# Moving the split of an expert's down weights one block later on ScalarE and VectorE

## The chip, the cores and the metric

The kernel runs on one core of a Trainium2 chip. The metric is the device time of one launch in microseconds (us). TensorE (PE) multiplies and transposes, ScalarE (ACT) and VectorE (DVE) do the elementwise work, GpSimd (POOL) gathers and scatters rows by indirect DMA, and SyncE (SP) issues the weight loads. Every engine has its own instruction stream; they meet only at semaphores.

## The reference, cut to what matters

The program computes one layer of a diffusion backbone over 512 latent tokens of width 1024: neighbourhood attention, a short convolution and a gated linear attention, merged and added to the stream, and then a mixture of experts. Only the last is touched by the change. Each token picks 8 of 64 experts, and every expert applies

```
hid = silu(xb @ w_gate[e]) * (xb @ w_up[e])
acc = acc.at[tok].add((hid @ w_down[e]) * w[:, None])
```

to the rows `xb` of the tokens that picked it, with `w_gate` and `w_up` 1024 x 256 and `w_down` 256 x 1024, all fp32.

## The kernel before, in words

The (token, expert) pairs are sorted by expert into **blocks** of up to 128 rows; a block belongs to one expert. This input has 68 blocks. Blocks come in pairs, the loop runs over pairs, and the first three pairs are written out ahead of it. The first block of each pair has an even number.

Every fp32 product is made of three matmuls of rounded parts (`mm3`, lines 231 to 233): high times high, high times low, low times high. So each matrix needs a high part, made by ACT as a rounding copy, and a low part, made by DVE as original minus high part.

An expert's weights come in three **pieces** of 1 MB: piece 0 and piece 1 are the two halves of gate and up (two loads each, line 1411), piece 2 is the down matrix (line 1414). There are three places for an expert, and each has room for three pieces. A block that starts a new expert is a **fill**: its three pieces are loaded and split. For another block of the same expert nothing is loaded; the semaphores are only counted on. A table in SBUF, `blktab`, says for each block which place it fills (0 for none), how often that place was filled, and so on; an engine reads an entry into a register with `look` (line 1388), a load from SBUF by its instruction stream.

The engines run the blocks as a software pipeline. In **step** n:

- SP loads pieces 0 and 1 of block n, then piece 2 of block n-1 (`load`, with `back` 0, 0 and 1), each as soon as its place has been used up by TensorE.
- PE transposes the rows of block n (line 1803) and the hidden values of block n-2 (1813), runs gate and up of block n-1 (`gate_up`), and then the down product of block n-2 (`down`). Before the down product it waits for the low part of the split weights (`mlo_done[2]`, line 1831) and for the low part of the hidden values (`hT_lod`, line 1834).
- ACT: high part of piece 0 of block n (`hi`, line 1689); high part of the rows of n (`rows_hi`, 1709); of the hidden values of n-2 (`hidden_hi`, 1717); high part of piece 1 of n (1689); result of n-3 out of PSUM (1725, 1726); silu of n-1 (1700); high part of piece 2 of n (1689).
- DVE: low part of piece 0 of n (`lo`, 1753); of the rows of n (1771); of the hidden values of n-2 (1778); of piece 1 of n (1753); silu times up of n-1 (1764); low part of piece 2 of n (1753).

`hi` waits on ACT for the piece's load to land; `lo` waits on DVE for `hi`.

`block_of(i, u, back, k)` gives the number of the block that stands `back` blocks behind the current one, and whether there is such a block; `u` is 0 for the even block of a pair and 1 for the odd one.

Of the kernel before, what the change touches and what calls it, by code (L numbers as in the profile page):

```python
# [21 lines left out]
NE, NG, TOPG, TOPK, FF = 64, 8, 4, 8, 256  # L22
# [93 lines left out]
def build(nc, x, c, ctx, c_ctx, w_mod, b_mod, g_norm1, g_norm2, w_in, na_rpb, w_branch_na, conv_w, w_branch_sc,  # L116
# [24 lines left out]
    with es:  # L141
# [35 lines left out]
        for i, (w, _, _) in enumerate(HALVES):  # L177
            per_slot[i % NRAW] += 32 if w == "w_sh" else 16
            arrive.append(per_slot[i % NRAW])
# [1111 lines left out]
        T_EXPERT, T_NEW, T_FILLS, T_BEFORE, T_SLOT = range(5)  # L1291
        NPL = 3
# [69 lines left out]
        def steps(eng, body, last, first=0):  # L1362

            n_pairs = eng.value_load(blkint[0:1, 1:2], min_val=MINP - PEEL, max_val=MAXP - PEEL) + PEEL
            for b in range(first, 2 * PEEL):
                body(b // 2, b % 2, None)
            with eng.Fori(PEEL, MAXP) as i:
                with eng.If(i < n_pairs):  # L1370
                    for u in range(2):
                        body(i, u, None)
            for k in range(last):
                body(n_pairs, k, k)
            return n_pairs

        def block_of(i, u, back, k):


            b = i * 2 + (u - back)  # L1380
            return b, (u - back) % 2, not (isinstance(b, int) and b < 0) and (k is None or back > k)

        def some(n):

            return not isinstance(n, int) or n > 0

        def look(eng, row, b, most):
            return eng.value_load(blktab[0:1, row, DS(b, 1)], min_val=0, max_val=most)

        def sent(i, u, back):  # L1390

            return i * 16 + ((u - back) // 2) * 16
# [253 lines left out]
        with nc.Block() as block:  # L1646
# [34 lines left out]
            @block.scalar  # L1681
            def _(act):
                def hi(b, new, fills, pc):

                    for place in range(NPL):
                        with act.If(new == place + 1):
                            s = 3 * place + pc
                            act.wait_ge(wland[s], fills * (32 if pc < 2 else 16))
                            act.activation(mhi[:, s, :], wraw[:, s], ACT.Copy).then_inc(mhi_done[pc], 1)  # L1689
                    with act.If(new == 0):  # L1690
                        act.wait_ge(mhi_done[pc], b)
                        act.sem_inc(mhi_done[pc], 1)

                def silu(i, u, k):
                    b, par, there = block_of(i, u, 1, k)
                    if there:
                        act.wait_ge(gu_done, b + 1)
                        if some(b - 1):
                            act.wait_ge(mhidd, b - 1)
                        act.activation(msg[:, par, :], PS[:, par, 0:FF], ACT.Silu).then_inc(silud, 1)  # L1700

                def rows_hi(i, u, k):
                    b, par, there = block_of(i, u, 0, k)
                    if there:
                        act.wait_ge(xT_t, b + 1)
                        if some(b - 1):
                            act.wait_ge(gu_done, b - 1)
                        for h in range(2):
                            act.activation(xT_hi[:, par, 4 * h:4 * h + 4, :], PS[:, 2 + h, :], ACT.Copy).then_inc(xT_hid, 1)  # L1709

                def hidden_hi(i, u, k):
                    b, par, there = block_of(i, u, 2, k)
                    if there:
                        act.wait_ge(hT_t, b + 1)
                        if some(b - 1):
                            act.wait_ge(dn_done, b - 1)
                        act.activation(hT2_hi[:, par], PS[:, par, 0:2 * P], ACT.Copy).then_inc(hT_hid, 1)

                def result(i, u, k):
                    b, par, there = block_of(i, u, 3, k)  # L1720
                    if there:
                        act.wait_ge(dn_done, b + 1)
                        if some(b - 1):
                            act.wait_ge(y_out[par], sent(i, u, 3))
                        act.activation(ysb[:, par, 0:512], PS[:, 4 + 2 * par, :], ACT.Copy)
                        act.activation(ysb[:, par, 512:], PS[:, 5 + 2 * par, :], ACT.Copy).then_inc(y_a, 1)  # L1726

                def body(i, u, k):
                    b, par, there = block_of(i, u, 0, k)
                    if there:  # L1730
                        new, fills = look(act, T_NEW, b, NPL), look(act, T_FILLS, b, NE)
                        if isinstance(b, int) and b == 1:
                            act.wait_ge(x1_out, 16)
                        hi(b, new, fills, 0)
                    rows_hi(i, u, k)
                    hidden_hi(i, u, k)
                    if there:
                        hi(b, new, fills, 1)
                    result(i, u, k)
                    silu(i, u, k)  # L1740
                    if there:
                        hi(b, new, fills, 2)
                steps(act, body, 3)

            @block.vector
            def _(dve):
                def lo(b, new, pc):

                    for place in range(NPL):
                        with dve.If(new == place + 1):  # L1750
                            s = 3 * place + pc
                            dve.wait_ge(mhi_done[pc], b + 1)
                            dve.tensor_tensor(mlo[:, s, :], wraw[:, s, :], mhi[:, s, :].bitcast(F), ALU.subtract).then_inc(mlo_done[pc], 1)  # L1753
                    with dve.If(new == 0):
                        dve.wait_ge(mlo_done[pc], b)
                        dve.sem_inc(mlo_done[pc], 1)

                def hidden(i, u, k):
                    b, par, there = block_of(i, u, 1, k)
                    if there:  # L1760
                        dve.wait_ge(silud, b + 1)
                        if some(b - 1):
                            dve.wait_ge(hT_t, b - 1)
                        dve.tensor_tensor(mhid[:, par, :], PS[:, par, FF:], msg[:, par, :], ALU.mult).then_inc(mhidd, 1)

                def rows_lo(i, u, k):
                    b, par, there = block_of(i, u, 0, k)
                    if there:
                        for h in range(2):
                            dve.wait_ge(xT_hid, b * 2 + (h + 1))  # L1770
                            dve.tensor_tensor(xT_lo[:, par, 4 * h:4 * h + 4, :], PS[:, 2 + h, :],  # L1771
                                              xT_hi[:, par, 4 * h:4 * h + 4, :].bitcast(F), ALU.subtract).then_inc(xT_lod, 1)

                def hidden_lo(i, u, k):
                    b, par, there = block_of(i, u, 2, k)
                    if there:
                        dve.wait_ge(hT_hid, b + 1)
                        dve.tensor_tensor(hT2_lo[:, par], PS[:, par, 0:2 * P], hT2_hi[:, par].bitcast(F), ALU.subtract).then_inc(hT_lod, 1)

                def body(i, u, k):  # L1780
                    b, par, there = block_of(i, u, 0, k)
                    if there:
                        new = look(dve, T_NEW, b, NPL)
                        lo(b, new, 0)
                    rows_lo(i, u, k)
                    hidden_lo(i, u, k)
                    if there:
                        lo(b, new, 1)
                    hidden(i, u, k)
                    if there:  # L1790
                        lo(b, new, 2)
                steps(dve, body, 3)

            @block.tensor
# [235 lines left out]
```

## Time and profile before

| | us |
|---|---|
| median of 3 runs | 1851.2 (1850.39 to 1858.97) |
| the profiled execution, its own time | 1856.28 |
| its span, first to last instruction | 1854.4 |
| expert stage: transposes of block 3 to those of block 67 | 1104.03 to 1750.59 |
| PE busy over the span | 1630.8 (88%) |
| DVE busy over the span | 1007.2 (54%) |
| ACT busy over the span | 814.8 (44%) |
| POOL busy over the span | 346.9 (19%) |

The expert stage takes 646.56 us of the span, in 64 steps, and PE is the busiest engine in it. Busy shares over the span mix it with the stages before it, so the prediction reads the stage by itself: the starts of PE's transposes (line 1803) mark the steps, and the length of a step over that of an unhindered one is what the stage loses there.

### The profile page before, as it was taken

To read this page: it belongs to the slowest core of one execution; us is meant where nothing else is said; L and a number is where in the kernel's file an instruction comes from. 1 tells how busy PE (TensorE), PEld (TensorE's weight loads), DVE (VectorE), ACT (ScalarE), POOL (GpSimd) and SP (SyncE) were. 2 spreads that over 40 slices of the span, in tenths; PEclk is the share of its full clock that TensorE was granted. 3 is DMA by queue.
4 is the path that set the end of the run, shared out by engine and by line. 5 is a ranking of instruction groups with operands and counts; after the bars stand their busy time and mean duration, and the time that the engine had idled before them with its cause. 6 is when DMAs were issued, how large, how long until landed. Compare 5 with 4: busy or idle time off the path is not lost. (4 is left out here: it accounts for less than half of the span.)

```text
span 1854.4 us, 29924 instructions
## 1 busy us (share of the span) xinstructions
PE 1630.8 (88%) x7670; PEld 1304.1 (70%) x7671; DVE 1007.2 (54%) x1224; ACT 814.8 (44%) x1076; POOL 346.9 (19%) x320
## 2 busy tenths in 40 slices
PE   4898999977888989999886879999999999999955
PEld 1786888853566867888665768877877877788732
DVE  2527862223664252333336676677676677667637
ACT  3415641134443222222213146677666677667600
POOL 1000000000000000000001024454444443354320
PEclk8898999987889989999987889999999999999978
DMA  9221121114323213322151368798788898768547
GB/s 342 86 69 30 31 59 56 61 51 137 104 84 117 91 46 99 106 92 91 69 193 54 114 216 281 246 332 291 276 307 279 286 332 312 282 239 303 196 156 330
DMA packets 119319, 317.29 MB, mean 171 GB/s; under 512 B 39590, under 2 KB 41902, under 8 KB 110544
## 3 DMA queue, kind: packets, MB, share of 16 engines
q1 hardware_dynamic: 99024, 281.00, 43.8%
q0 software_dynamic: 20224, 35.37, 5.4%
q8 instruction: 40, 0.66, 0.1%
q14 instruction: 31, 0.25, 0.0%
HBM read 312.09 MB, written 42.91 MB: 191 GB/s over the span
## 5 line engine op out<-in xcount | busy, mean ns | idle before, releaser
L1753 DVE TENSOR_TENSOR mlo<-wraw,mhi 128x2048 fp32r<-128x2048 f32 x156 | 355.4, 2288 | 139.0 <-ACT mhi L1689 138.7
L1689 ACT ACTIVATE mhi<-wraw 128x2048 fp32r<-128x2048 f32 x156 | 298.2, 1920 | 114.5 <-issue 69.1
L226 DVE TENSOR_TENSOR wlo<-raw,whi 128x2048 fp32r<-128x2048 f32 x51 | 116.6, 2291 | 310.3 <-ACT whi L218 310.3
L218 ACT ACTIVATE whi<-raw 128x2048 fp32r<-128x2048 f32 x51 | 97.5, 1913 | 371.2 <-PE PS L233 368.1
L231 PE MATMUL PS<-mhi,xT_hi 128*128 x544 | 220.1, 405 | 0.0
L233 PE MATMUL PS<-mlo,xT_hi 128*128 x544 | 213.9, 393 | 0.0
L232 PE MATMUL PS<-mhi,xT_lo 128*128 x544 | 212.8, 391 | 0.0
L1670 POOL DMA_INDIRECT y_dram<-ysb,slotcur x68 | 121.4, 1785 | 327.1 <-ACT ysb L1726 319.6
L231 PE MATMUL PS<-hT_hi,whi 128*128 128x512 f32 x416 | 165.2, 397 | 13.9 <-PEq L1024 6.1
L232 PE MATMUL PS<-hT_hi,wlo 128*128 128x512 f32 x416 | 164.2, 395 | 0.0
L233 PE MATMUL PS<-hT_lo,whi 128*128 128x512 f32 x416 | 164.0, 394 | 0.0
L231 PE MATMUL PS<-mhi,hT_hi 128*128 x272 | 112.1, 412 | 28.5 <-ACT ysb L1726 26.4
L1427 POOL DMA_INDIRECT xg<-h_dram,idxcur x68 | 113.9, 1675 | 58.2 <-POOL idxcur L1424 57.4
L233 PEld LDWEIGHTS PS<-mlo,xT_hi 128*128 128x128 f32 x544 | 102.8, 189 | 22.9
L232 PEld LDWEIGHTS PS<-mhi,xT_lo 128*128 128x128 f32 x544 | 103.3, 190 | 19.9
L231 PEld LDWEIGHTS PS<-mhi,xT_hi 128*128 128x128 f32 x544 | 103.7, 191 | 19.1
L233 PE MATMUL PS<-mlo,hT_hi 128*128 x272 | 110.4, 406 | 0.0
L232 PE MATMUL PS<-mhi,hT_lo 128*128 x272 | 110.1, 405 | 0.0
L231 PEld LDWEIGHTS PS<-hT_hi,whi 128*128 128x128 f32 x416 | 79.7, 192 | 31.9 <-DVE wlo L226 6.5
L1771 DVE TENSOR_TENSOR xT_lo<-PS,xT_hi 128x512 fp32r<-128x512 f32 x136 | 87.2, 682 | 10.2 <-ACT xT_hi L1709 5.2
L233 PEld LDWEIGHTS PS<-hT_lo,whi 128*128 128x128 f32 x416 | 79.5, 191 | 16.9
L232 PEld LDWEIGHTS PS<-hT_hi,wlo 128*128 128x128 f32 x416 | 79.8, 192 | 16.4
(357 smaller groups left out, 2958.7 us busy)
## 6 DMA issues: line engine op xcount, KB each, us to landing
wraw<-in_w_exp_gate_dram SPq DMA_DIRECT2D x104, 512.0 KB, 4.5
wraw<-in_w_exp_up_dram SPq DMA_DIRECT2D x104, 512.0 KB, 5.9
wraw<-in_w_exp_down_dram SPq DMA_DIRECT2D x52, 1024.0 KB, 5.9
raw<-in_w_in_dram SPq DMA_DIRECT2D x36, 1024.0 KB, 5.0
wmr<-in_w_mod_dram SPq DMA_DIRECT2D x32, 512.0 KB, 4.4
yb<-y_dram SPq DMA_DIRECT2D x8, 2048.0 KB, 29.2
wm<-in_w_mod_dram SPq DMA_DIRECT2D x8, 1024.0 KB, 14.4
raw<-in_w_branch_gla_dram SPq DMA_DIRECT2D x4, 1024.0 KB, 4.9
```

The source lines that it names most:

```text
L218: act.activation(whi[:, i % NSPLIT], raw[:, i % NRAW], ACT.Copy).then_inc(hi_done, 1)
L226: dve.tensor_tensor(wlo[:, i % NSPLIT], raw[:, i % NRAW], whi[:, i % NSPLIT].bitcast(F), ALU.subtract)\
L231: pe.matmul(o, ahi, bhi, start=start, stop=False)
L232: pe.matmul(o, alo, bhi, start=False, stop=False)
L233: return pe.matmul(o, ahi, blo, start=False, stop=stop)
L1427: pool.indirect_dma_start(xg[:, par, :], None, h2_dram, bass.IndirectOffsetOnAxis(ap=idxcur[:, par:par + 1], axis=0), bounds_check=SEQ - 1 ...
L1670: pool.indirect_dma_start(y_dram, bass.IndirectOffsetOnAxis(ap=slotcur[:, par:par + 1], axis=0), ysb[:, par, :], None, bounds_check=SEQ * ...
L1689: act.activation(mhi[:, s, :], wraw[:, s], ACT.Copy).then_inc(mhi_done[pc], 1)
L1753: dve.tensor_tensor(mlo[:, s, :], wraw[:, s, :], mhi[:, s, :].bitcast(F), ALU.subtract).then_inc(mlo_done[pc], 1)
L1771: dve.tensor_tensor(xT_lo[:, par, 4 * h:4 * h + 4, :], PS[:, 2 + h, :], xT_hi[:, par, 4 * h:4 * h + 4, :].bitcast(F), ALU.subtract).then_i ...
```

## The change

The high and low parts of piece 2 are made one step later. In step n ACT and DVE now finish with piece 2 of block n-1, not of block n. SP's loads, their order, and TensorE's program are not touched. Since the last piece of a step now belongs to another block than the first two, its table entries are needed as well: in an odd step they are kept in registers from the even one, in an even step of the loop (and of the written-out pairs) they are read again.

```
+                def news(i, u, back, k):
+                    b, par, there = block_of(i, u, back, k)
+                    return (b, look(act, T_NEW, b, NPL), look(act, T_FILLS, b, NE)) if there else None
+
                 def body(i, u, k):
-                    b, par, there = block_of(i, u, 0, k)
-                    if there:
-                        new, fills = look(act, T_NEW, b, NPL), look(act, T_FILLS, b, NE)
-                        if isinstance(b, int) and b == 1:
+
+                    before = last[0] if u and k is None else news(i, u, 1, k)
+                    now = last[0] = news(i, u, 0, k)
+                    if now:
+                        if isinstance(now[0], int) and now[0] == 1:
                             act.wait_ge(x1_out, 16)
-                        hi(b, new, fills, 0)
+                        hi(*now, 0)
                     rows_hi(i, u, k)
                     hidden_hi(i, u, k)
-                    if there:
-                        hi(b, new, fills, 1)
+                    if now:
+                        hi(*now, 1)
                     result(i, u, k)
                     silu(i, u, k)
-                    if there:
-                        hi(b, new, fills, 2)
+                    if before:
+                        hi(*before, 2)
                 steps(act, body, 3)
...
+                def news(i, u, back, k):
+                    b, par, there = block_of(i, u, back, k)
+                    return (b, look(dve, T_NEW, b, NPL)) if there else None
+
                 def body(i, u, k):
-                    b, par, there = block_of(i, u, 0, k)
-                    if there:
-                        new = look(dve, T_NEW, b, NPL)
-                        lo(b, new, 0)
+                    before = last[0] if u and k is None else news(i, u, 1, k)
+                    now = last[0] = news(i, u, 0, k)
+                    if now:
+                        lo(*now, 0)
                     rows_lo(i, u, k)
                     hidden_lo(i, u, k)
-                    if there:
-                        lo(b, new, 1)
+                    if now:
+                        lo(*now, 1)
                     hidden(i, u, k)
-                    if there:
-                        lo(b, new, 2)
+                    if before:
+                        lo(*before, 2)
                 steps(dve, body, 3)
```

How this stands in ACT's instruction stream: at the end of block 0, the first of the written-out blocks, the branches and copies of piece 2 are gone (one of the three places is shown; line numbers are those of the kernel before where the two agree).

```order
 L1690 COMPARE_AND_BRANCH
 L1690 UNCONDITIONAL_BRANCH
-L1686 COMPARE_AND_BRANCH
-L1688 REGISTER_ALU
-L1689 ACTIVATE mhi<-wraw 128x2048
-L1686 UNCONDITIONAL_BRANCH
...
-L1690 COMPARE_AND_BRANCH
-L1690 UNCONDITIONAL_BRANCH
 L1388 TENSOR_LOAD blktab
```

They come back at the end of the next block; in the loop the same rows stand at the same place and work on the block before.

At the head of the loop, ahead of an even block, ACT reads `blktab` (TENSOR_LOAD, with register instructions around it) four times where it read twice.

```order
 L1370 COMPARE_AND_BRANCH
 L1388 ISA
+L1388 TENSOR_LOAD blktab
+L1388 ISA x3
+L1388 TENSOR_LOAD blktab
+L1388 ISA x3
 L1388 TENSOR_LOAD blktab
 L1388 ISA x3
```

Both new reads stand between the last piece of the odd step and piece 0 of the even one. DVE has one more read at the same place.

## Rows read from the trace of the kernel before

**Rows 1.** The page: DVE's splits (count, busy us, mean ns), POOL's gathers (one a block).

```profile
L1753 DVE TENSOR_TENSOR mlo<-wraw,mhi 128x2048 fp32r<-128x2048 f32 x156 | 355.4, 2288 | 139.0 <-ACT mhi L1689 138.7
...
L1427 POOL DMA_INDIRECT xg<-h_dram,idxcur x68 | 113.9, 1675 | 58.2 <-POOL idxcur L1424 57.4
```

**Rows 2.** Waits of PE and ACT, 1104.03 to 1750.59: total us, times, longest.

```profile
PE PS L231 <- ACT ysb L1726: 26.4, 13, 3.5
...
ACT mhi L1689 <- DMA wraw<-in_w_exp_down_dram: 44.5, 22, 4.3
```

**Rows 3.** Busy us by stretch (steps 13-21, 26-32, 42-52, 64-66), then clock, DMA share, GB/s.

```profile
1197.57:1293.70 96.13, 89.37 (x415) 73.26 (x414) 75.55 (x63) 73.28 (x81) 44.63 (x35) 0.95 0.84 295
...
1331.03:1404.20 73.17, 66.82 (x323) 54.70 (x322) 54.31 (x47) 51.63 (x60) 34.81 (x28) 1.00 0.86 299
...
1489.87:1614.15 124.28, 111.38 (x508) 90.22 (x507) 90.62 (x75) 86.55 (x98) 50.27 (x46) 0.95 0.88 311
...
1717.66:1750.59 32.93, 30.25 (x139) 24.73 (x139) 26.61 (x22) 26.29 (x28) 14.45 (x11) 0.95 0.71 245
```

**Rows 4.** PE in time order: transposes that open steps 33 and 34.

```profile
1404.20 1.04 PE L1803 MATMUL PS<-ident,xg 128*128 128x128 f32 x8
...
1413.53 1.04 PE L1803 MATMUL PS<-ident,xg 128*128 128x128 f32 x8
```

**Rows 5.** ACT in time order, end of step 15 and start of step 16.

```profile
1227.36 1.92 ACT L1689 ACTIVATE mhi<-wraw 128x2048 fp32r<-128x2048 f32 x1 [3.88 <-DMA wraw<-in_w_exp_down_dram]
1229.64 1.92 ACT L1689 ACTIVATE mhi<-wraw 128x2048 fp32r<-128x2048 f32 x1 [0.36 <-issue]
```

**Rows 6.** DVE in time order, step 16: low part of the hidden values.

```profile
1235.00 0.41 DVE L1778 TENSOR_TENSOR hT_lo<-PS,hT_hi 128x256 fp32r<-128x256 f32 x1
```

**Rows 7.** PE in time order, step 16: first matmul of the down product.

```profile
1235.67 0.49 PE L231 MATMUL PS<-mhi,hT_hi 128*128 x1 [2.87 <-ACT ysb L1726]
```

**Rows 8.** ACT's table reads, 1247.9 to 1249.4: ns min/median/max, first and last start.

```profile
L1388 ACTq TENSOR_LOAD <-blktab x2: 278/278/278, 1248.2 to 1248.8; - x2
```

**Rows 9.** ACT's place branches, 1222.9 to 1227.9: ns, first and last start.

```profile
L1686 ACTq COMPARE_BRANCH  x3: 40/45/45, 1223.1 to 1227.4; - x3
```

**Rows 10.** ACT in time order, end of step 17 and start of step 18.

```profile
1246.90 0.38 ACT L1700 ACTIVATE msg<-PS 128x256 f32<-128x256 f32 x1 [1.59 <-PE PS L233]
1247.39 1.92 ACT L1689 ACTIVATE mhi<-wraw 128x2048 fp32r<-128x2048 f32 x1
1249.66 1.92 ACT L1689 ACTIVATE mhi<-wraw 128x2048 fp32r<-128x2048 f32 x1 [0.35 <-issue]
```

**Rows 11.** DVE in time order, step 18: low part of the hidden values.

```profile
1255.02 0.41 DVE L1778 TENSOR_TENSOR hT_lo<-PS,hT_hi 128x256 fp32r<-128x256 f32 x1
```

**Rows 12.** PE in time order, step 18: first transposes, first down matmul.

```profile
1249.43 0.82 PE L1803 MATMUL PS<-ident,xg 128*128 128x128 f32 x6
...
1256.03 0.39 PE L231 MATMUL PS<-mhi,hT_hi 128*128 x1
```

**Rows 13.** Two stretches of 10 us, columns as in rows 3.

```profile
1540.00:1550.00 10.00, 7.05 (x21) 5.17 (x20) 8.52 (x8) 8.41 (x10) 3.83 (x3) 0.69 0.92 319
1560.00:1570.00 10.00, 8.94 (x44) 7.15 (x42) 8.65 (x7) 7.64 (x10) 1.85 (x1) 1.00 0.90 324
```

**Rows 14.** SP in time order: loads of down matrices, blocks 41 and 50 (and 51).

```profile
1483.43 0.34 SPq L1414 DMA_DIRECT2D wraw<-in_w_exp_down_dram  x1
...
1584.28 8.15 SPq L1414 DMA_DIRECT2D wraw<-in_w_exp_down_dram  x2
```

**Rows 15.** SP's waits, 1466 to 1584.

```profile
SPq L1406 <- PE PS L233: 1.3, 1, 1.3
```

**Rows 16.** ACT in time order, end of step 50.

```profile
1591.93 1.92 ACT L1689 ACTIVATE mhi<-wraw 128x2048 fp32r<-128x2048 f32 x1 [2.91 <-DMA wraw<-in_w_exp_down_dram]
```

**Rows 17.** PE in time order: transposes that open steps 51 and 52.

```profile
1591.69 1.04 PE L1803 MATMUL PS<-ident,xg 128*128 128x128 f32 x8
...
1604.41 0.84 PE L1803 MATMUL PS<-ident,xg 128*128 128x128 f32 x3
```

More of the change, by code:

```diff
@@ L1726, in result @@
                         act.activation(ysb[:, par, 512:], PS[:, 5 + 2 * par, :], ACT.Copy).then_inc(y_a, 1)
+                last = [None]
+                def news(i, u, back, k):
+                    b, par, there = block_of(i, u, back, k)
+                    return (b, look(act, T_NEW, b, NPL), look(act, T_FILLS, b, NE)) if there else None
                 def body(i, u, k):
-                    b, par, there = block_of(i, u, 0, k)
-                    if there:
-                        new, fills = look(act, T_NEW, b, NPL), look(act, T_FILLS, b, NE)
-                        if isinstance(b, int) and b == 1:
+                    before = last[0] if u and k is None else news(i, u, 1, k)
+                    now = last[0] = news(i, u, 0, k)
+                    if now:
+                        if isinstance(now[0], int) and now[0] == 1:
                             act.wait_ge(x1_out, 16)
-                        hi(b, new, fills, 0)
+                        hi(*now, 0)
                     rows_hi(i, u, k)
                     hidden_hi(i, u, k)
-                    if there:
-                        hi(b, new, fills, 1)
+                    if now:
+                        hi(*now, 1)
                     result(i, u, k)
                     silu(i, u, k)
-                    if there:
-                        hi(b, new, fills, 2)
+                    if before:
+                        hi(*before, 2)
                 steps(act, body, 3)
@@ L1778, in hidden_lo @@
                         dve.tensor_tensor(hT2_lo[:, par], PS[:, par, 0:2 * P], hT2_hi[:, par].bitcast(F), ALU.subtract).then_inc(hT_lod, 1)
+                last = [None]
+                def news(i, u, back, k):
+                    b, par, there = block_of(i, u, back, k)
+                    return (b, look(dve, T_NEW, b, NPL)) if there else None
                 def body(i, u, k):
-                    b, par, there = block_of(i, u, 0, k)
-                    if there:
-                        new = look(dve, T_NEW, b, NPL)
-                        lo(b, new, 0)
+                    before = last[0] if u and k is None else news(i, u, 1, k)
+                    now = last[0] = news(i, u, 0, k)
+                    if now:
+                        lo(*now, 0)
                     rows_lo(i, u, k)
                     hidden_lo(i, u, k)
-                    if there:
-                        lo(b, new, 1)
+                    if now:
+                        lo(*now, 1)
                     hidden(i, u, k)
-                    if there:
-                        lo(b, new, 2)
+                    if before:
+                        lo(*before, 2)
                 steps(dve, body, 3)
```

## The prediction

> **What bounds the kernel now.** I read the page first for the shape of the program, then the busy time by stretch, then PE's waits, then the engines in time order around one such wait. Only the expert stage can change. It works through 68 blocks; DVE splits 156 pieces in it, three for each of 52 fills [rows 1]; the written-out blocks and the last ones have no stall of the kind below, so I count from step 3 on.
>
> An unhindered step is the distance between two openings of PE with nothing between them: 1413.53 - 1404.20 = 9.33 us [rows 4]. Four stretches, in which fills follow each other, are longer than their steps would be at 9.33 [rows 3]: steps 13 to 21, 96.13 - 9 x 9.33 = 12.16; steps 26 to 32, 73.17 - 7 x 9.33 = 7.86; steps 42 to 52, 124.28 - 11 x 9.33 = 21.65; steps 64 to 66, 32.93 - 3 x 9.33 = 4.94. Together 46.6 us: what there is to be had.
>
> Why they are long: PE waits ahead of the down product, 26.4 us in 13 waits [rows 2]; the rest is the lower clock after the longer ones (0.95 in three of the stretches [rows 3]) and short waits. The list names ACT's result copy as releaser, but that is only the last thing that ended. In step 16 DVE ends the low part of the hidden values at 1235.00 + 0.41 = 1235.41 [rows 6] and PE starts 0.26 later, after a gap of 2.87 [rows 7]. Those values were late since DVE and ACT were late: ACT had waited 3.88 us for the down matrix of block 15, and came to piece 0 of block 16 at 1229.64 only [rows 5]. In the stage ACT waits 44.5 us, 22 times, for down matrices and nothing of note for gate and up [rows 2], because SP loads the down matrix of block n behind gate and up of block n+1, while ACT wants it ahead of them.
>
> **Part 1: the wait is taken out of the way.** The high part of a down matrix now comes a step later than it lands at best, and stands behind work whose loads went out before it. So the order in which ACT wants pieces becomes the order in which SP sends them. In the stretches of 9, 7 and 3 steps I expect the stalls to go whole: 12.16 + 7.86 + 4.94 = 24.96 us. The lateness that has to be covered there is at most the 4.3 us of the longest wait [rows 2], and the move gives ACT some 9 us: in an unhindered fill step the down piece starts 0.49 us behind the silu, 1247.39 against 1246.90 [rows 10], and now does so one step of 9.33 later.
>
> **Part 2: the long stretch gives back only a part.** From 1466 to 1584 SP waited 1.3 us in all [rows 15]: it issues without rest, and that is its pace, not the places' or TensorE's. From the down load of block 41 to that of block 50 are nine fills in 1584.28 - 1483.43 = 100.85 us, 11.2 each [rows 14], against a step of 9.33. SP's program is not changed, so in a row of eleven fills its loads fall behind by 1.9 us a step and take up the slack that the change gives. At the end of the row: the down matrix of block 50 was there at 1591.93 [rows 16]. It is wanted, behind the silu of step 51, 7.29 us into that step (step 18 opens at 1249.43 [rows 12], so step 17 at 1240.10, and the down piece starts at 1247.39 [rows 10]). So step 51 can open at 1591.93 - 7.29 = 1584.6, where it opened at 1591.69 [rows 17]: 7.1 earlier. Step 51 itself took 1604.41 - 1591.69 = 12.72 [rows 17], 3.4 over 9.33, and that goes too, since what it waited for is now early: 10.5. With what the clock still cost in step 52 I take 11 of the 21.65, and as bounds 7 (the first term alone) and 21.65.
>
> **Part 3: what is added.** DVE and ACT do the same copies as before. New are reads of the table ahead of every even step: two on ACT, one on DVE. Two reads that follow each other start 0.6 us apart [rows 8] (the load takes 278 ns, the register instructions around it the rest), so ACT's stream grows by 1.2 us there. Does this hide behind a copy? The stream runs ahead of the engine, but not beyond an instruction that still waits: while ACT waited for block 15's down matrix, two of the three place branches ran at 1223.1 and after, and the third at 1227.4, when the copy had begun [rows 5, 9]. So everything behind the silu has to fit behind its start. In step 17 to 18 it did not fit even before: piece 2 ends at 1247.39 + 1.92 = 1249.31 and piece 0 starts at 1249.66, with 0.35 us for which nothing but the stream is to blame [rows 10]. With two reads more that gap is 1.55, and piece 0, the rows and the hidden values are later by 1.2.
>
> Is there cover for it? In step 18 the hidden values' low part ends at 1255.02 + 0.41 = 1255.43 [rows 11]; with the 0.26 of above PE could go at 1255.69, and it went at 1256.03 for its own sake [rows 12]. The cover is 0.34, and 1.2 - 0.34 = 0.86, say 0.9 us, is a new wait of PE in each even step that is a fill. ACT's copies of piece 0 fall in 20 such steps between 3 and 66; 15 of them lie outside the long stretch (8, 10, 14, 16, 18, 20, 26, 30, 32, 34, 38, 56, 62, 64, 66), and inside it SP's pace covers them. 15 x 0.9 = 13.5 us. Bounds: 0 if the reads hide after all, and for the other end the clock, below. DVE's extra read is hidden: its stream has the 1.92 us of ACT's copy of piece 0 to run in, while DVE waits for it.
>
> The page "Perfetto Trace Analysis" of the Trainium skill says in its section "DVE / Act Engine Instruction (TENSOR_ADD, Activation, etc)" that an instruction is pushed into a wait queue and the sequencer is then free for the next one. By that rule the reads would run while the silu still waits, nothing would be added, and the sum would be lower by the 13.5. The branch at 1227.4 does not agree [rows 9], and I go by the row.
>
> **What the move does to PE's wait for the down weights.** Their low part is now made at the end of step n+1 and used near the end of step n+2. High part from 7.29 to 9.21 of its step, low part 2.29 long [rows 1] to about 11.5, which is 2.2 of the next step; PE wants it at 1256.03 - 1249.43 = 6.60 [rows 12]. 4.4 us are left. No cost, and none in SP's places, which are freed by PE as before. In the last steps every engine first runs out its loop; I put nothing there.
>
> **The sum.** -24.96 - 11 + 13.5 = -22.5 us. The profiled execution took 1856.28, so 1833.8; of it 1854.4 is its span, and nothing around the span changes. Its own time is 5.1 above the median of the three runs, 1851.2, and the same 22.5 off that is 1828.7. I forecast 1829.
>
> **The rivals.**
> (a) The reads run while the silu waits and cost nothing: 1851.2 - 36 = 1815. Against it stand the branch that came with the copy [rows 9] and the 0.35 us that did not hide before [rows 10]; for it, that I know the price of two reads from one pair only. It is what the skill's rule above gives. Chance 0.15.
> (b) The wait moves to gate and up. Piece 0 of the next block is what ACT wants first; if it lands no sooner than the down matrix did, rows of fills keep SP's pace. Then the 9 steps of the first stretch, at 96.13 / 9 = 10.7 each, keep their length, and the long one keeps 11 x 1.9 = 20.6 of its loss; 7.86 + 4.94 + 1 are gained, and 11 even steps outside these pay 0.9 each: -13.8 + 9.9 = -4, 1847. Against: the loads of piece 0 and 1 go out ahead of the down matrix, and ACT has no listed wait for them. Chance 0.20.
> (c) Slower: the new waits in even steps pull the clock down. TensorE's granted clock was 0.69 over 10 us in which it was busy 7.05 [rows 13], 3.1 us lost; with the 0.9 that is 4 us a step, 15 x 4 - 36 = +24, 1875. It decides from 36 / 15 = 2.4 us a step on. Against: in the ten us from 1560 PE also stood for 1.06 us, and was granted the full 2.4 GHz [rows 13]. Chance 0.12. [...]
> (d) Nothing happens, the late hidden values having another cause than the down wait. Rows 5 to 7 speak against it. Chance 0.03.
>
> **The numbers.** My forecast, with its own range of 1820 to 1838, has the remaining 0.50. A difference of 0.5%, 9.3 us, is about what a measurement of this kernel can tell from none. Faster by more: 0.50 + 0.15 and a little of (b), 0.67; within: 0.21; slower: 0.12. The range goes from a little below (a), 1812, to 1853, which takes in (b) and (d) and leaves out (c) and the far end of (a).
>
> **What would show it.** In the profile after: ACT's waits for down matrices near 0 outside the long row of fills, and some waits in it, now partly for gate or up; the stretches with steps 13 to 21, 26 to 32 and 64 to 66 shorter; even fill steps of about 10.2 us and odd ones of 9.3 to 9.4; ACT's gap ahead of piece 0 of even steps 1.5 us; TensorE's clock at 1.00 there. I am wrong if even fill steps stay at 9.33 (a), if rows of fills still take 10.7 us a step with ACT waiting for gate and up (b), or if the clock of the quiet stretches falls below 1.00 (c).

## The result, and the profile after

The changed kernel took 1847.4 us (median of 20 runs, 1840.33 to 1855.13), the kernel before, on the same chip, 1856.9 us (20 runs): a ratio of 0.9955, 95% interval 0.9942 to 0.9969, or 8.4 us less. The direction was as forecast, the size was not: 22.5 us had been forecast. The profiled execution took 1844.82 us, its span 1843.0; from the transposes of block 3 to those of block 67 it is 1102.61 to 1739.79, 637.18 us where it was 646.56. So 9.4 of the 11.4 us by which the span is shorter lie in the expert stage.

PE's waits in the stage (total us, times, longest), to be held against [rows 2]; `issue` means that the profile names nothing that PE waited for, and some lines were moved by the edit (1803 is 1816 now, 1753 is 1760):

```profile
PE PS L1816 <- DMA xg<-h_dram,idxcur: 16.6, 10, 3.5
PE PS L231 <- ACT ysb L1726: 7.9, 13, 1.1
PE PS L1816 <- issue: 1.1, 6, 0.2
```

The wait ahead of the down product fell from 26.4 us to 7.9, and is nowhere over 1.1. The first line is the surprise: ten waits for gathered rows ahead of the transposes. In the kernel before there were two:

```profile
PE PS L1803 <- DMA xg<-h_dram,idxcur: 1.4, 2, 1.2
```

The four stretches after, columns as in [rows 3]:

```profile
1198.21:1294.25 96.04, 87.24 (x415) 71.68 (x414) 77.05 (x63) 71.34 (x80) 45.17 (x35) 0.98 0.87 301
1332.01:1402.78 70.77, 66.53 (x322) 54.97 (x323) 51.49 (x46) 51.38 (x60) 32.81 (x28) 1.00 0.88 307
1489.31:1601.35 112.04, 106.51 (x507) 87.39 (x507) 88.54 (x75) 86.56 (x98) 64.55 (x46) 0.98 0.92 327
1708.91:1739.79 30.88, 30.52 (x139) 24.95 (x140) 24.36 (x22) 24.18 (x27) 12.83 (x11) 0.94 0.72 256
```

Only the long row gained much: 124.28 - 112.04 = 12.2. The other three, from which 24.96 us were to go, gained 0.1, 2.4 and 2.1. ACT has no listed wait for a down matrix any more, against 44.5 us [rows 2], so the move did what it was made for. What the even steps pay is seen at the start of step 16, first ACT's copies, then its table reads there, then PE's down product in step 18:

```profile
1225.51 1.92 ACT L1689 ACTIVATE mhi<-wraw 128x2048 fp32r<-128x2048 f32 x1
1228.85 1.91 ACT L1689 ACTIVATE mhi<-wraw 128x2048 fp32r<-128x2048 f32 x1 [1.42 <-issue]
```
```profile
L1388 ACTq TENSOR_LOAD <-blktab x4: 275/280/287, 1226.3 to 1228.2; - x4
```
```profile
1258.99 0.49 PE L231 MATMUL PS<-mhi,hT_hi 128*128 x1 [0.58 <-ACT ysb L1726]
```

Four reads follow the start of piece 2's copy, and piece 0 starts 1.42 us after its end, where it was 0.36 [rows 5] and 0.35 [rows 10]: 1.1 more, 1.2 forecast. PE waits 0.58 ahead of the down product of step 18, and the step takes 10.31 us.

**The new wait, followed back.** PE at the opening of step 16, then POOL and DVE ahead of it:

```profile
1231.16 1.96 PE L1816 MATMUL PS<-ident,xg 128*128 128x128 f32 x8 [3.45 <-DMA xg<-h_dram,idxcur]
```
```profile
1216.15 2.04 POOL L1670 DMA_INDIRECT y_dram<-ysb,slotcur  x1 [6.80 <-ACT ysb L1726]
1218.19 1.69 POOL L1424 COPY idxcur<-tokidx 128x1 uint32 x1
1220.73 2.22 POOL L1427 DMA_INDIRECT xg<-h_dram,idxcur  x1 [0.85 <-POOL idxcur L1424]
```
```profile
1217.56 4.49 DVE L1760 TENSOR_TENSOR mlo<-wraw,mhi 128x2048 fp32r<-128x2048 f32 x2
```

The same place in the kernel before, POOL and then DVE:

```profile
1214.12 2.04 POOL L1670 DMA_INDIRECT y_dram<-ysb,slotcur  x1 [2.54 <-ACT ysb L1726]
1216.15 0.20 POOL L1424 COPY idxcur<-tokidx 128x1 uint32 x1
1217.20 2.40 POOL L1427 DMA_INDIRECT xg<-h_dram,idxcur  x1 [0.85 <-POOL idxcur L1424]
```
```profile
1216.40 4.49 DVE L1753 TENSOR_TENSOR mlo<-wraw,mhi 128x2048 fp32r<-128x2048 f32 x2 [0.80 <-ACT mhi L1689]
```

In POOL's program the gather of block 16 stands behind the scatter of block 11, and that waits for ACT's result copy. Then POOL copies one column of row numbers (0.20 us undisturbed) and issues the gather (1.03). Before, the copy fell into DVE's gap of 0.80, in which DVE waited for ACT. Now DVE goes into the two splits at the turn of the step without a gap; the copy, begun inside the first, takes 1.69 and ends with it, and the gather, issued inside the second, takes 2.22. Step 15 opened at 1218.23: the issue ends 4.7 us into it, where it ended 1219.60 - 1216.29 = 3.3 into it before, and the rows come too late. The transfer was a slow one as well: PE could start 10.4 us after the issue began, where the median gather lands after 6.6. After such a wait the clock sometimes falls too; step 16 (us, busy PE to POOL, clock):

```profile
1231.16:1242.19 11.03, 11.03 (x47) 9.42 (x47) 6.52 (x7) 6.38 (x8) 2.79 (x4) 0.85 0.86 298
```

### The profile page after: what moved, and what is told of

It is laid out like the page before. It is cut to its first block and busy times, and to the rows that moved or that the text cites. A ratio compares the mean times of both kernels' runs of the same rounds, so it can differ in the third digit from the quotient of the medians.

```text
span 1843.0 us, 30278 instructions
## 1 busy us (share of the span) xinstructions
PE 1622.0 (88%) x7670; PEld 1297.7 (70%) x7671; DVE 1007.2 (55%) x1224; ACT 814.4 (44%) x1076; POOL 341.0 (19%) x320
## 5 line engine op out<-in xcount | busy, mean ns | idle before, releaser
L231 PE MATMUL PS<-mhi,hT_hi 128*128 x272 | 108.1, 397 | 9.2 <-ACT ysb L1726 7.9
L233 PE MATMUL PS<-mlo,hT_hi 128*128 x272 | 106.4, 391 | 0.0
L232 PE MATMUL PS<-mhi,hT_lo 128*128 x272 | 106.0, 390 | 0.0
L1816 PE MATMUL PS<-ident,xg 128*128 128x128 f32 x544 | 76.7, 286 | 28.4 <-DMA xg<-h_dram,idxcur 16.6
L1816 PEld LDWEIGHTS PS<-ident,xg 128*128 128x128 f32 x544 | 70.9, 192 | 41.2 <-issue 37.7
```

The costliest lines, as they stand in the source:

```text
L231: pe.matmul(o, ahi, bhi, start=start, stop=False)
L232: pe.matmul(o, alo, bhi, start=False, stop=False)
L233: return pe.matmul(o, ahi, blo, start=False, stop=stop)
L1816: mm = pe.transpose(PS[:, 2 + c // 4, (c % 4) * P:(c % 4 + 1) * P], xg[:, par, c:D:KD], ident[:, :])
```

## The experiments

All are told against the kernel before, run beside them on the same chip. "Stage" is the time from the opening of step 3 to that of step 67 in the profiled execution.

| run | ratio, 95% interval | us | stage |
|---|---|---|---|
| the change | 0.9955 (0.9942 to 0.9969) | -8.4 | 637.2 |
| 1 ACT's reads later | 0.9882 (0.9862 to 0.9902) | -21.9 | 628.0 |
| 2 gather earlier | 0.9865 (0.9842 to 0.9887) | -25.0 | 623.7 |
| 3 both | 0.9818 (0.9800 to 0.9835) | -33.8 | 612.7 |
| 4 before, gather earlier | 1.0010 (0.9995 to 1.0026) | +1.9 | 645.8 |
| 5 index copy earlier | 0.9899 (0.9858 to 0.9941) | -18.8 | 624.2 |
| 6 reads later, index copy earlier | 0.9823 (0.9786 to 0.9860) | -32.9 | 616.2 |
| 7 gather earlier, two reads more | 1.0057 (1.0032 to 1.0081) | +10.6 | 658.2 |
| 8 DVE alone | 1.0004 (0.9979 to 1.0028) | +0.7 | 643.9 |
| 9 halved splits | 0.9944 (0.9931 to 0.9957) | -10.4 | 631.8 |
| 10 as 3, halved splits | 0.9873 (0.9857 to 0.9889) | -23.5 | 623.5 |
| 11 as 10, PE's read later | 0.9784 (0.9756 to 0.9811) | -40.1 | 611.5 |
| 12 as 3, PE's read later | 0.9790 (0.9764 to 0.9817) | -39.0 | 609.4 |

### Runs 1 to 4: the reads and the gather, each alone

Run 1, in ACT's body (the reads for the step's own block stay ahead of piece 0):

```diff
-                    before = last[0] if u and k is None else news(i, u, 1, k)
+                    before = last[0]
                     now = last[0] = news(i, u, 0, k)
...
                         hi(*now, 1)
+                    if not (u and k is None):
+                        before = news(i, u, 1, k)
                     result(i, u, k)
```

> The changed kernel, with ACT's two reads of the table for the block before moved from the head of an even step to the place behind the copy of piece 1, where they can run while that copy runs. Theory 1 (the reads did all the harm: they make ACT late in even fill steps, PE waits ahead of the down product for that, and the result copy, the scatter and the gather queued behind it on POOL come late, so that PE waits for gathered rows at the end of the next odd step): both kinds of wait go, 14.7 us of excess in even fill steps outside steps 42 to 52 and 15.0 us in odd ones, so about 8.4 + 29.7 = 38 us below the kernel before, 32 to 40; waits of PE for gathered rows back to about 1.4 us in all. Theory 2 (gathers land late because weights now stream without a pause): only the even steps gain, 8.4 + 14.7 = 23 us below the kernel before, and PE's 16.6 us of waits for gathered rows stay.

Measured: 21.9 us below (18 to 26). PE's waits:

```profile
PE PS L1818 <- DMA xg<-h_dram,idxcur: 14.7, 9, 4.0
...
PE PS L231 <- ACT ysb L1726: 0.4, 2, 0.3
```

The waits ahead of the down product are all but gone, the waits for rows are not. **Theory 1 falls in its second half**: the reads make the even steps long, but without them the gathers are late all the same. The time is the one that theory 2 gave; runs 5 and 6 come back to it.

Run 2, in POOL's body: the scatter's own issue, with its wait for ACT (`scatter`, now of block n-5), stands one block later in the program, behind the next gather; only the copy of its row numbers (`slots`, of block n-4) stays.

```diff
-                    scatter(i, u, k)
-                n_pairs = steps(pool, body, 4)
+                    scatter(i, u, k)
+                    slots(i, u, k)
+                n_pairs = steps(pool, body, 5)
```

> The changed kernel, with POOL's order turned: the gather of block n+1 goes ahead of the scatter of block n-4, whose wait for ACT's result it no longer shares; so it can go out almost a step earlier. The reads stay. Theory 1: PE's waits for gathered rows go (16.6 us to under 2), the even fill steps keep their 10.3 to 10.7 us; 8.4 + 15.0 = 23 us below the kernel before. Theory 2: the same, as a step more is enough for a slower transfer. Theory 3 (the wait for rows only stands where some other lateness would stand): PE waits the same time somewhere else, 8 to 12 us below the kernel before.

Measured: 25.0 us below (21 to 29), and no wait for rows is left. Of their 16.6 us, 8.5 came back ahead of the down product (16.4 in place of 7.9), but theory 3, by which all of them would have, falls. The list begins with:

```profile
PE PS L231 <- ACT ysb L1732: 16.4, 17, 1.5
```

> Both: reads behind piece 1 and the gather ahead of the scatter. Theory 1: the gather has nothing left to give once the reads are out of the way, so the same as with the reads moved alone, 38 us below the kernel before (32 to 40). Theory 2: both parts add up, 23 + 15 = 38 us below, but 15 us below the kernel with the reads moved alone.

Run 3 measured 33.8 us below (31 to 37), against 38 expected, and 12 below run 1, to which theory 1 put it equal. PE's longest entry in the list of waits, and the four stretches:

```profile
PE PS L231 <- DVE hT_lo L1793: 3.2, 6, 0.9
```
```profile
1195.42:1281.77 86.35, 85.19 (x415) 70.24 (x414) 75.68 (x63) 71.65 (x80) 51.88 (x36) 1.00 0.88 314
1320.05:1386.30 66.25, 66.18 (x323) 55.00 (x324) 51.98 (x46) 51.21 (x60) 34.44 (x28) 1.00 0.92 325
1471.62:1580.12 108.50, 105.09 (x506) 86.03 (x507) 88.81 (x75) 86.54 (x98) 62.16 (x44) 1.00 0.95 335
1684.63:1713.76 29.13, 28.61 (x139) 23.53 (x139) 26.13 (x22) 24.43 (x27) 14.61 (x9) 1.00 0.79 274
```

With both obstacles out of the way the three shorter stretches give 9.8 + 6.9 + 3.8 = 20.5 us of the 24.96 that were to go, the long one 15.8.

> The kernel before with POOL's order turned alone, a control. PE waited 1.4 us in all for gathered rows there, so all theories: within 2 us of the kernel before. If it gains over 5 us, the gathers were a bound already and the change did not make them one.

Run 4: no gain, as expected (1.9 us above, interval -1 to +5). In the kernel before the gathers came in time as they were; with the change some no longer did.

### Runs 5 and 6: is the gather issued late, or slowly carried?

By theory 2 the transfers themselves had become slow. From issue to landing (last number, median us) a gather takes about as long before as after. (The line of the kernel before has this time for its odd blocks only; reckoned over all 63 from their landings it is 6.5 there.)

```profile
xg<-h_dram,idxcur POOLq DMA_INDIRECT x63, 6.4
```
```profile
xg<-h_dram,idxcur POOLq DMA_INDIRECT x63, 6.6
```

The median does not settle it, though: the seven gathers that are named below took 8.2 to 10.3 us in the changed kernel.

In run 5 the order scatter, gather stays; only the copy of the row numbers (`index`) is taken out of `gather` and goes ahead of the scatter. The scatter of block n-5 stands in `body` of block n here, ahead of the gather of block n, which is the order as it was:

```diff
-                    if not (isinstance(i, int) and i == 0):
+                    later = not (isinstance(i, int) and i == 0)
+                    if later:
+                        index(pool, i, u, k)
+                    scatter(i, u, k)
+                    if later:
                         gather(pool, i, u, k)
-                    scatter(i, u, k)
...
+                    slots(i, u, k)
```

> The changed kernel, with the copy of the index column taken out from between POOL's scatter and its gather and put ahead of the scatter; the gather still follows the scatter that waits for ACT's result. In the changed kernel the late gathers (those of the blocks 16, 20, 22, 32, 44, 48, 64) begin 2.5 us into the step and end their issue at 4.7, as copy and gather each run into a split of DVE; they land 6 to 8 us later. Theory 4 (the issue is late): it ends 1 to 2.7 us sooner, PE's 16.6 us of waits for rows fall to 3 to 7, and the kernel is about 20 us below the kernel before (17 to 22). Theory 2 (the transfer is slow whenever it starts, since weights fill the DMA engines): the waits stay over 10 us, 8 to 13 below.

Measured: 18.8 us below (11 to 26). POOL at the same place, with step 15 opening at 1218.78, and PE's waits:

```profile
1216.72 2.03 POOL L1683 DMA_INDIRECT y_dram<-ysb,slotcur  x1 [6.67 <-ACT ysb L1743]
1219.06 2.23 POOL L1434 DMA_INDIRECT xg<-h_dram,idxcur  x1 [0.31 <-issue]
```
```profile
PE PS L231 <- ACT ysb L1743: 15.5, 17, 1.8
...
PE PS L1833 <- DMA xg<-h_dram,idxcur: 0.5, 1, 0.5
```

The issue ends 2.5 us into the step in place of 4.7, and the waits for rows fall from 16.6 to 0.5: **theory 4 holds, and theory 2, by which over 10 us would have stayed, falls**. The seven gathers still took 6.0 to 9.2 us, and PE waited nowhere over 0.5 for them. The transfer has a part in the size all the same. In the changed kernel eleven gathers end their issue 4.7 us or more into the step; the seven that took 8.2 to 10.3 us cost 1.6 to 3.5 us of wait each, the four that took 6.4 to 7.2 cost 0 to 0.8. The late issue takes the slack away, and a slow transfer then shows. Why those seven took long stays open.

> The same early index copy with ACT's reads moved behind piece 1. With the reads moved alone, PE's waits for rows stayed at 14.7 us and the kernel was 22 us below the kernel before; with the gather a step earlier as well, 36. Theory 4: waits for rows under 6 us, 31 to 35 below. Theory 2: waits over 10 us, 20 to 25 below.

Measured: 32.9 us below (26 to 40), waits for rows 0.7 us: what run 3 gained, by another way.

### Run 7: the price of the reads

The kernel of run 2, with two reads more in ACT's body:

```diff
                     before = last[0] if u and k is None else news(i, u, 1, k)
+                    if not u and k is None:
+                        news(i, u, 1, k)
                     now = last[0] = news(i, u, 0, k)
```

> The price of the reads by itself: the kernel with the gather a step earlier, with two more reads of the table by ACT ahead of every even step of the loop, whose values are not used (four extra reads then, where the change has two and the kernel with both parts none). Two reads cost 24.3 against 35.8 us there, 11.5 us for 20 even fill steps. By the stream's arithmetic (1.2 us of stream for two reads, the cover of 0.34 us a step already used up) the next two cost 15 to 24 us: the kernel ends up 0 to 9 us below the kernel before. In proportion to the first two: 13 below. If the reads hide and something else made the 11.5: 24 below, as without them.

Measured: 10.6 us above the kernel before, 36 above run 2, where 15 to 24 was the most that was expected. The even steps show why: step 10, in which PE stood for 1.90 us, and step 18, in which it stood for 1.70, each as a window:

```profile
1166.62:1179.71 13.09, 11.19 (x47) 8.81 (x46) 10.50 (x8) 8.12 (x9) 5.52 (x4) 0.87 0.74 248
1251.20:1262.52 11.32, 9.62 (x48) 7.80 (x47) 8.93 (x8) 8.90 (x10) 3.94 (x4) 1.00 0.88 310
```

Step 18 took 10.32 in run 2, so two reads cost 1.0 us there, near the 1.2 of the stream's arithmetic. In step 10 the granted clock was 0.87 as well, and PE needed 11.19 us for the same work in place of 9.62. The reads do not hide, and in such steps (eight in the stage) their wait is paid a second time in clock.

### Run 8: DVE's half alone

ACT's body is that of the kernel before, DVE's that of the changed one.

> Half of the change: DVE makes the low part of the down piece one step later, ACT the high part in the same step as before. If ACT's wait for the down matrix, with the next step's rows and hidden values queued behind it, is what made PE wait (the prediction's account): ACT's waits for down matrices stay (44.5 us before), PE's stalls too, within 6 us of the kernel before. If DVE's wait was what counted: about 20 us below, as DVE no longer stands behind it.

Measured: no difference (0.9979 to 1.0028). PE's wait ahead of the down product is 28.2 us, ACT's for down matrices 51.7:

```profile
PE PS L231 <- ACT ysb L1726: 28.2, 21, 2.7
```
```profile
ACT mhi L1689 <- DMA wraw<-in_w_exp_down_dram: 51.7, 25, 3.5
```

So DVE's half alone gives nothing; it was ACT's wait, with rows and hidden values queued behind it, that held PE. ACT's half alone was not run.

### Runs 9 to 12: how POOL is held up, and what came instead

```diff
-   dve.tensor_tensor(mlo[:, s, :], wraw[:, s, :], mhi[:, s, :].bitcast(F), ALU.subtract).then_inc(mlo_done[pc], 1)
+   for h in (slice(0, 1024), slice(1024, 2048)):
+       ins = dve.tensor_tensor(mlo[:, s, h], wraw[:, s, h], mhi[:, s, h].bitcast(F), ALU.subtract)
+   ins.then_inc(mlo_done[pc], 1)
```

> The changed kernel with each of DVE's splits (128x2048, 2.29 us) made as two instructions of 128x1024; nothing else is touched. In the changed kernel POOL's index copy and gather issue take their short time (0.20 and 1.03 us) unless a split runs, and end about when the split ends. Theory 4 in its sharper form (one running split holds POOL up until that instruction ends): POOL now gets its turn at the boundary between the halves, the late gathers end their issue some 1.2 us sooner (about 3.5 us into the step in place of 4.7), PE's 16.6 us of waits for rows fall to 5 to 9, and the kernel is 13 to 18 us below the kernel before. Rival (POOL is held up as long as DVE is at work on splits, whatever their cut, or the overlap is chance): waits for rows stay over 12 us, 5 to 10 below.

Measured: 10.4 us below (8 to 13), short of the 13 to 18 of theory 4. Yet its mechanism shows. POOL's scatters, gathers and index copies in the stage (busy us, mean ns), of the changed kernel and then of run 9:

```profile
L1670 POOL DMA_INDIRECT y_dram<-ysb,slotcur x64 | 118.7, 1855 | 297.3 <-ACT ysb L1726 291.3 <-issue 5.0 <-POOL slotcur L1665 1.0
L1427 POOL DMA_INDIRECT xg<-h_dram,idxcur x63 | 107.0, 1699 | 53.7 <-POOL idxcur L1424 52.8 <-DMA y_dram<-ysb,slotcur 0.9
L1424 POOL COPY idxcur<-tokidx 128x1 uint32 (+1 forms) x63 | 36.4, 577 | 0.0
```
```profile
L1670 POOL DMA_INDIRECT y_dram<-ysb,slotcur x64 | 76.5, 1196 | 393.4 <-ACT ysb L1726 386.4 <-issue 7.0
L1427 POOL DMA_INDIRECT xg<-h_dram,idxcur x63 | 74.7, 1186 | 53.7 <-POOL idxcur L1424 53.7
L1424 POOL COPY idxcur<-tokidx 128x1 uint32 (+1 forms) x63 | 16.6, 264 | 0.0
```

The seven late gathers end their issue 1.5 to 1.8 us into the step, and no wait for rows is listed. But a wait of PE at the same place, of which the profile names no cause, rose from 1.1 us to 7.7, and in run 10 from 1.7 to 10.7:

```profile
PE PS L1818 <- issue: 7.7, 13, 1.2
```

> The kernel with the reads behind piece 1 and the gather ahead of the scatter, with the halved splits as well. There no wait for rows is left that they could take away: 33 to 38 us below the kernel before, like without them (36). If the second instruction of each split costs the step something, less far below.

Measured: 23.5 us below (21 to 27): 10 worse than run 3, so halving costs something of its own.

```profile
PE PS L1826 <- issue: 10.7, 18, 1.2
```

PE reads the table twice ahead of an even step. In run 10 17 of its reads took over 0.5 us, where 0.31 is usual, and 14 of them stand right ahead of a step that PE opened late. One took 1.275 us at 1322.2; DVE's and SP's reads of the same moment were slow too, and the three ended within some 0.2 us of each other (1323.4 to 1323.6):

```profile
L1388 DVEq TENSOR_LOAD <-blktab x2: 308/766/1225, 1321.5 to 1322.2; - x2
```
```profile
L1388 SPq TENSOR_LOAD <-blktab x1: 964/964/964, 1322.7 to 1322.7; - x1
```

So one of PE's two reads was moved to where its stream runs ahead of the matmuls:

```diff
-                    before = last_slot[0] if u and k is None else slot_of(i, u, 2, k)
+                    before = last_slot[0]
                     slot = last_slot[0] = slot_of(i, u, 1, k)
...
                     gate_up(i, u, k, slot, 0)
+                    if not (u and k is None):
+                        before = slot_of(i, u, 2, k)
                     gate_up(i, u, k, slot, 1)
```

> In both kernels with halved splits PE waits for nothing that the profile names ahead of the transposes that open even steps, 10.7 us in 18 waits where the reads and the gather were moved too; its own table reads there take over 0.5 us in 17 cases (0.31 otherwise). This kernel is that one with one of PE's two reads ahead of an even step moved to between the two halves of gate and up, where PE's stream is ahead of the matmuls. If the slow reads are the wait: 10.7 us fall to under 4, and the kernel is 32 to 37 us below the kernel before, where it was 24. If the wait is another: still 9 to 12 us of it, 22 to 26 below.

Measured: 40.1 us below (35 to 45), more than the 32 to 37 expected; the wait of 10.7 us is off the list, which now begins with:

```profile
PE PS L231 <- DVE hT_lo L1795: 6.2, 8, 1.9
```

> The best kernel so far (ACT's reads behind piece 1, the gather ahead of the scatter, splits whole) with PE's read moved in the same way. Its waits of this kind were 1.7 us: 0 to 2 us better than that one, so 34 to 38 us below the kernel before.

Measured: 39.0 us below (34 to 44). Runs 11 and 12 can't be told apart; either is the best version found, some 2% under the kernel before and 31 us under the change as it was made. Why PE's reads are so often slow stays open. The halves are not the whole reason: run 12, with whole splits, also has 17 reads over 0.5 us, but all of them begin within 2 us of the opening of an even step, where PE's stream is ahead and none is followed by a late opening.

## Why the prediction was wrong in size

**The step that failed** is in Part 1: "In the stretches of 9, 7 and 3 steps I expect the stalls to go whole." The stalls ahead of the down product did go, but the stretches got only 4.5 us shorter, where 24.96 less 0.9 in each of their 9 even fill steps would be 16.9. What took their place was PE's wait for gathered rows: 16.6 us in the stage, 9.2 of them in these three stretches, where steps 16 and 64 also lost 1.7 us each at a clock of 0.85. This wait is in no term of the sum and in no rival: the rivals looked at gate and up, at the reads and at the clock, and POOL's queue was not followed at all. With it taken away (run 2) the kernel is 25.0 us below the kernel before, where 22.5 were forecast, so this one missing term is about the size of the miss. That run 2 comes so near the forecast is in part luck, as two terms were off in opposite ways: the three stretches gained 13.2 us there and not 16.9, the long one 15.0 and not 11.

The kernel before had it in the open. PE's list there holds two waits for rows, and step 36 opens with the longer one, 1.15 us, behind a copy and an issue of POOL that were held up just as in step 15 after:

```profile
1433.48 0.71 PE L1803 MATMUL PS<-ident,xg 128*128 128x128 f32 x4 [1.15 <-DMA xg<-h_dram,idxcur]
```
```profile
1422.58 2.35 POOL L1424 COPY idxcur<-tokidx 128x1 uint32 x1
1425.78 2.24 POOL L1427 DMA_INDIRECT xg<-h_dram,idxcur  x1 [0.85 <-POOL idxcur L1424]
```

Elsewhere POOL came through by what the change takes away, as two places show: in step 15 in the gap in which DVE waited for ACT; and where PE stalled in an even step (step 20, 15.68 us long) the scatter was out early, and the gather of block 22 began at 1282.93, 1.4 us ahead of the opening of step 21.

**Where the delay came from.** The prediction asked of DVE's moved work only whether DVE has time for it. It has; but a copy or an issue that POOL begins while a split runs does not end before the split does. Counted over the stage of the changed kernel, all 24 of POOL's copies of row numbers (for gathers and scatters) that begin inside a split end some 0.04 us after it, and none that meets no split takes over 0.21. The Trainium skill states this on the page "SBUF — State Buffer": in "Who interferes with whom", that a VectorE instruction with two SBUF inputs contends with a GpSimd instruction that reads SBUF, and in "Terms", that the loser is blocked for the full instruction. The trace agrees for the copy, 1.69 us where 0.20 is usual, and run 9 shows that the hold ends with the instruction, as halves of 1.22 us cut the mean copy from 577 to 264 ns. The issue of the gather was held too, 2.22 us where 1.03 is usual; all 78 issues of gathers and scatters that begin inside a split end some 0.9 us after it.

**Part 2** (the long row gives back 11 of 21.65): 12.2 measured, but partly by luck. The row had waits for rows in it that Part 2 did not know (2.5 and 1.6 us, at the opening of steps 44 and 48); with both obstacles gone, in run 3, it gave back 15.8. That it does not give back all fits the bound that Part 2 puts on it, the loads: the DMA share of the row is 0.95 in run 3. SP's pace was not fixed at 11.2 us a fill, though: from the down load of block 41 to that of block 50 it was (1579.62 - 1482.30) / 9 = 10.8 after, and 10.8 again in run 3.

**Part 3** (13.5 us for the reads): right in kind and near in size. 1.1 us of stream where 1.2 were reckoned, PE waits 0.58 in step 18 where 0.9 were. Three pairs differ only in where ACT's two reads stand: the change and run 1, runs 2 and 3, runs 5 and 6. By their ratios the reads cost 13.5, 8.8 and 14.1 us, by their stages 9.2, 11.0 and 8.1. In the changed kernel some of this price is hidden: where PE has just waited for rows, it hardly waits again ahead of the down product (step 32: 0.0 us of idle PE, and 1.38 in run 2, both at a clock of 1.00). That is most of the difference between the 7.9 us of such waits there and the 16.4 in run 2. By the rule of the Trainium skill's page "Perfetto Trace Analysis" that the prediction weighs (section "DVE / Act Engine Instruction (TENSOR_ADD, Activation, etc)") the reads would have cost nothing. The runs do not agree: two more cost 1.0 us a step and over in run 7.

**The rivals.** (a) did not come about. (b) gave 1847 us, which is the time measured, and the first stretch kept its 10.7 us a step; but that is chance, as its mechanism is absent: ACT has no listed wait for gate or up in the changed kernel. The wait moving there shows in small once the rest is gone: in run 3 ACT waits for them.

```profile
ACT mhi L1695 <- DMA wraw<-in_w_exp_up_dram: 11.3, 12, 2.1
```

(c), the clock, was not set off by the waits of 0.6 to 1.1 us in the even steps: in step 14 of the changed kernel, with one of 1.05, it was 1.00. But a lower clock is there in run 7, and after three of the waits for rows: steps 16, 44 and 64 are each 1.5 to 1.7 us over 9.33 at a clock of 0.85, with PE busy all through them. (d) is excluded by runs 3 and 8.

**No wait of PE for the down weights** is listed, as the prediction had it.

## What to carry to other kernels

When a stall is taken out, list for every engine what is ready in time only because of the stall, or of the idle gaps that it makes elsewhere; that is the next wait. Follow the queue of the engine that isn't in the diff: here the gather stood behind a scatter, the scatter behind ACT, and both were held up by DVE. In this kernel a register read from SBUF was cheap where the engine's stream runs ahead of its work, and dear at the turn of a step (runs 1, 7 and 11).

## What the hardware showed beyond that

While VectorE subtracts two SBUF tiles in fp32 (128x2048, 2.29 us), a copy on GpSimd that begins inside it ends only with it (24 of 24), and the issue of an indirect DMA some 0.9 us after it (78 of 78). Cut into two instructions the subtraction takes 2.35 us, and the mean issue of a scatter falls from 1855 to 1196 ns. A table read into a register, usually 0.27 to 0.31 us, once took 1.0 to 1.3 us on three engines at about the same time; ahead of a step's first instruction such a read is a wait of PE that no list puts a name to.
